# Moving the copy of "the value rows one row down" from ScalarE's DMA queue to SyncE's, as one 127-row copy in place of a 112-row and a 15-row one, in a streaming encoder layer

## The chip, the cores and the metric

One Trainium2 chip, one NeuronCore of it. The metric is the time of one launch on the device in microseconds. Three runs of the kernel before gave 1590.04, 1589.07 and 1586.15 us; their median, 1589.07 us, is the time before.

## The reference

One layer of a hybrid encoder over 2048 prompt rows (with 16 learned rows ahead of them) and 32 sample rows of width 1024. Each row is normalised and projected to queries, keys and values of three mixers and to a gate; the mixers' outputs are gated, projected back and added to the input. What matters here is the second mixer, stick-breaking attention, and the third, a gated delta rule over blocks of 64 rows:

```
u = rmsnorm(h) @ w_in                      # split into qa ka va qb kb vb xc ac bc z
o_a = sliding-window attention(qa, ka, va)
w[q, k] = exp(log_beta[q, k] + sum over later visible keys of log_keep)     # B
o_b = w @ vb
o_c = gated delta rule(silu(conv(xc)), gates(ac, bc))                       # C
h = h + rmsnorm((concat(o_a, o_b, o_c) * silu(z)) @ w_out)
```

The kernel writes the weights w of B as differences of a running product. It therefore multiplies that product not with the rows of vb but with the difference of each row and the one before it, which is what this change touches.

## The kernel before

Rows lie in 17 tiles of 128 (`TILES`), 2176 columns in all (`T`), six column blocks of 384 (`NB`). The layer is a chain of stages, each of them one block of programs, one for each engine; a stage begins when every engine has ended the one before:

- `rows_and_conv` computes the rows `vrow` (values of A and B and the gates) and the convolved inputs of C, which it stores to the scratch tensor `cv`.
- `delta_net` (L854) runs the gated delta rule, tile by tile in the loop over `m`: 18 passes, each with five levels of a triangular inverse (`invert`, L1109), each level a ping-pong between TensorE, ScalarE and VectorE.
- `window_attention`, `stick_breaking` and `output` follow.

Since the delta rule alone would leave TensorE waiting, both first stages weave a `SideProjection` (L734) into it: the projection of 17 tiles of weights by the six column blocks, 102 units of 8 pieces of 3 matmuls. Eight units are done in `rows_and_conv` (`begun` is 8); the others in `delta_net`, where `POINTS` (L910) says how many pieces TensorE does at each of the 13 points of a pass (8, 5, then 4 and 1 five times, then 4). The life of a unit `n`:

- TensorE makes it (`products`, L780) in one of two PSUM buffers `acc`, so unit `n` waits until unit `n - 2` is `staged`.
- ScalarE copies it to one of two SBUF buffers `side_stage` (`keep`, L808, the copy at L813). That copy waits for the store of unit `n - 2`:

```
if n >= 2:
    act.wait_ge(self.stored[n % 2], 16 * (n // 2))
```

- SyncE stores it (`store`, L837, issued at L841). Ahead of the first store of the stage, SyncE loads the weights of tiles 6 and 7 (`load`, L834). All this is in `transfers` (L843), which is the whole of SyncE's program in the stage.

GpSimd issues the loads of the projection's rows (`load_rows`, L825). ScalarE issues the loads of the convolved tiles (`load_tile`, L1161 and L1162), two tiles in flight, and the stores of C's outputs. In ScalarE's program `keep_beside` places a unit's copy between the copies that the inverse waits for: in `keep_turned(m, l)` it stands ahead of the copy `xh` at L1147, without which TensorE's `level_x` can't go on.

The shifted rows: `vprev[r, m]` is row `r - 1` of tile `m` of `vrow` (its 256 columns of B, 1 KB), and for `r = 0` the last row of tile `m - 1`. It is filled by DMA from `vrow`, on the chip from SBUF to SBUF, at `m == 0` of ScalarE's program (`previous_rows`). GpSimd subtracts from pass 4 on, two tiles in each pass (`value_differences`, L940). In the stage `stick_breaking`, SyncE does the same for 128 of the 256 cached rows with one copy of 127 rows of 1 KB each from HBM (L1726), behind which it issues other transfers of the start of that stage:

```
sp.dma_start(vcprev[1:P, 0, :], old[0:P - 1, :]).then_inc(cache_in, 16)
```

Of the kernel before, what the change touches and what calls it, by code (L numbers as in the profile page):

```python
# [23 lines left out]
P = 128  # L24
# [8 lines left out]
TILES = -(-(SROW + NSAMP) // P)  # L33
T = TILES * P
LAST = TILES - 1
# [61 lines left out]
def stream_layer(nc, io):  # L97
    top = ExitStack()
    with top:
# [8 lines left out]
        def sb(name, shape, dt=F32, st=top):  # L108
            return st.enter_context(nc.sbuf_tensor(fresh(name), shape, dt))
# [4 lines left out]
        def sem(name, st):  # L114
            return nc.alloc_semaphore(name=fresh(name))
# [7 lines left out]
        vrow = sb("vrow", [P, TILES, RV], st=mixers)  # L123

        bcols = slice(VAW, VAW + VBW)
# [728 lines left out]
        def delta_net(cx, side, begun):  # L854
# [6 lines left out]
            with ExitStack() as st:  # L861
# [17 lines left out]
                vprev = sb("vprev", [P, TILES, VBW], st=st)  # L879
                prev_in, diff_done, first_zero = (sem(n, st) for n in ("prev_in", "diff_done", "first_zero"))  # L880
# [46 lines left out]
                with nc.Block() as block:  # L927
                    @block.sync
                    def _(sp):
                        side.transfers(sp, begun)  # L930

                    @block.gpsimd
                    def _(pool):
                        def triangle_gates(m):
                            if m:
                                pool.wait_ge(dec_ready, m)
                            pool.tensor_tensor(tg[:, :, :], wide(cf[:, C_CTRI:C_CTRI + CH], 4),
                                               cx["g"][:, m, :].unsqueeze(2).to_broadcast([P, 4, CH]), ALU.mult).then_inc(tg_ready, 1)

                        def value_differences(tiles_):  # L940
                            for m in tiles_:
                                if m == 0:
                                    pool.wait_ge(prev_in, 48)
                                    pool.wait_ge(first_zero, 1)
                                pool.tensor_tensor(vrow[:, m, bcols], vprev[:, m, :], vrow[:, m, bcols], ALU.subtract).then_inc(diff_done, 1)

                        pool.memset(vprev[0:1, 0, :], 0.0).then_inc(first_zero, 1)
                        pool.dma_start(onorm[:, :], io["onorm_c"].to_broadcast([P, HD])).then_inc(onorm_in, 16)
                        triangle_gates(0)
                        for step, end in enumerate(side.step_end):  # L950
                            if end <= begun:
                                side.load_rows(pool, step)
                        for m in range(TILES + 1):
                            if m < TILES:
                                pool.wait_ge(at_ready, 4 * m + 4)
                                for l in range(LEVELS):
                                    if m and l:
                                        pool.wait_ge(y_ready, NL * (m - 1) + l)
                                    elif m:
                                        pool.wait_ge(xt0_ready, m)  # L960
                                    pool.tensor_tensor(atl[:, l], at[:, :, :], wide(lvl(l), 4), ALU.mult).then_inc(level, 1)  # L961
                                if m + 1 < TILES:
                                    triangle_gates(m + 1)
                            for step in steps_done(m, range(0, 7)):
                                side.load_rows(pool, step)
                            if m:
                                pool.wait_ge(o_rstd, m)
                                pool.tensor_tensor(osq[:, :, :], oo[:, :, :], ors[:, :].unsqueeze(2).to_broadcast([P, 4, HD]),  # L968
                                                   ALU.mult).then_inc(o_scaled, 1)
                                if m == 1:  # L970
                                    pool.wait_ge(onorm_in, 16)
                                else:
                                    pool.wait_ge(ot_ready, m - 1)
                                pool.wait_ge(o_scaled, m)
                                pool.tensor_tensor(oo[:, :, :], osq[:, :, :], wide(onorm[:, :], 4), ALU.mult).then_inc(o_normed, 1)
                            for step in steps_done(m, range(7, len(POINTS))):
                                side.load_rows(pool, step)
                            if m >= 4:
                                value_differences(range(2 * (m - 4), min(2 * (m - 3), TILES)))
                        for a, name in enumerate(("p_c_ssm", "s_c_ssm")):  # L980
                            pool.wait_ge(state_ready, 2 * (2 * TILES - 1) + 2 * a)
                            for par in range(2):
                                pool.dma_start(io[name][0, 0].rearrange("(a b) k v -> b k a v", b=2)[par],
                                               S[par * CH:par * CH + CH, a]).then_inc(out_done, 16)
                        pool.wait_ge(out_done, 64)
# [157 lines left out]
                    def _(act):  # L1143
# [17 lines left out]
                            act.dma_start(qk_ring[:, m % 3], cv[0:4, :, cols(m)].rearrange("k p t -> p k t")).then_inc(tile_in, 16)  # L1161
                            act.dma_start(v_ring[:, m % 2], cv[4:6, :, cols(m)].rearrange("k p t -> p k t")).then_inc(tile_in, 16)  # L1162

                        def previous_rows():
                            for to in (slice(1, 113), slice(113, P)):
                                act.dma_start(vprev[to, :, :], vrow[to.start - 1:to.stop - 1, :, bcols]).then_inc(prev_in, 16)
                            act.dma_start(vprev[0:1, 1:TILES, :], vrow[P - 1:P, 0:LAST, bcols]).then_inc(prev_in, 16)

                        act.preload_act_table_set(LN_EXP)
                        load_tile(0)  # L1170
                        for m in range(TILES + 1):
                            if m < TILES:
                                act.wait_ge(dec_ready, m + 1)
                                if m:
                                    act.wait_ge(at_ready, 4 * m)
                                    act.wait_ge(qk_ready, m)
                                for h in range(4):
                                    act.activation(dec[:, h, :], b_dec[:, h, :], ACT.Exp, bias=cx["ngc"][:, m, h:h + 1]).then_inc(dec_done, 1)
                                act.wait_ge(rows_ready, m + 1)
                                if m >= 2:  # L1180
                                    act.wait_ge(r_ready, 8 * (m - 1))
                                act.activation(vr[:, m % 2], b_dr[:, 2:4, :].rearrange("p a (b v) -> p (a b) v", b=2), ACT.Copy).then_inc(v_kept, 1)
                                if m + 1 < TILES:
                                    load_tile(m + 1)
                                if m == 0:
                                    previous_rows()
                                keep_beside(m, (0, 1))
                                for l in range(1, 5):
                                    keep_turned(m, l)
                            else:  # L1190
                                keep_beside(m, range(len(POINTS)))
                            if m:
                                act.wait_ge(o_rss, m)
                                act.activation(oln[:, :], oss[:, :], ACT.Ln, bias=eps, scale=1.0 / HD).then_inc(o_ln, 1)
                                act.wait_ge(o_ln, m)
                                act.activation(ors[:, :], oln[:, :], ACT.Exp, scale=-0.5).then_inc(o_rstd, 1)  # L1196
                            if m < TILES:
                                keep_turned(m, 5)
                                keep_beside(m, (12,))
                            if m:  # L1200
                                act.wait_ge(ot_ready, m)
                                if m >= 2:
                                    act.wait_ge(o_stored, 16 * (m - 1))
                                act.activation(o_stage, b_ot.rearrange("p (a t) -> p a t", a=2), ACT.Copy).then_inc(ot_kept, 1)
                                act.wait_ge(ot_kept, m)
                                act.dma_start(mix[6:8, :, cols(m - 1)].rearrange("k p t -> p k t"), o_stage).then_inc(o_stored, 16)
# [985 lines left out]
```

## Time and profile before

| | |
|---|---|
| median of three runs | 1589.07 us (1586.15 to 1590.04) |
| the profiled execution's own time | 1590.04 us |
| its span, first to last instruction | 1588.4 us |
| granted TensorE clock, mean | 0.961 of full speed |
| TensorE busy | 1457.9 us, 92% of the span |
| VectorE, ScalarE, GpSimd busy | 799.5, 709.7 and 389.0 us |

The profile's times are counted from the span's first instruction. 1.6 us of the execution lie outside the span. `delta_net` takes from 311 to some 800 us of it. A DMA shows twice: the time that the engine spent on issuing it (marked with a q behind the engine, as ACTq), and the time from issue to landing. The DMA share is the mean over 16 DMA engines, so that 0.0625 is one engine at work.

### The profile page before, as it was taken

To read this page: it belongs to the slowest core of one execution; us is meant where nothing else is said; L and a number is where in the kernel's file an instruction comes from. 1 tells how busy PE (TensorE), PEld (TensorE's weight loads), DVE (VectorE), ACT (ScalarE), POOL (GpSimd) and SP (SyncE) were. 2 spreads that over 40 slices of the span, in tenths; PEclk is the share of its full clock that TensorE was granted. 3 is DMA by queue.
4 is the path that set the end of the run, shared out by engine and by line. 5 is a ranking of instruction groups with operands and counts; after the bars stand their busy time and mean duration, and the time that the engine had idled before them with its cause. 6 is when DMAs were issued, how large, how long until landed. Compare 5 with 4: busy or idle time off the path is not lost. (4 is left out here: it accounts for less than half of the span.)

```text
span 1588.4 us, 31497 instructions
## 1 busy us (share of the span) xinstructions
PE 1457.9 (92%) x12700; PEld 1202.3 (76%) x12700; DVE 799.5 (50%) x1546; ACT 709.7 (45%) x1494; POOL 389.0 (24%) x364
## 2 busy tenths in 40 slices
PE   6999997789999999999999969977999999599996
PEld 5999996679888888888898845544656666477775
DVE  5656667213334333335333247766877786443341
ACT  4477776411122112122211146653656666556663
POOL 0022322213211223322231025540000000255462
PEclk9999998889999999999999979998999999799998
DMA  8554436285334233512447041122000005556551
GB/s 253 165 144 149 123 109 167 85 216 146 91 110 110 84 106 106 151 58 78 113 132 197 34 161 54 54 70 88 1 15 15 1 2 175 155 158 206 158 166 53
DMA packets 201571, 177.06 MB, mean 111 GB/s; under 512 B 30098, under 2 KB 187223, under 8 KB 201431
## 3 DMA queue, kind: packets, MB, share of 16 engines
q1 hardware_dynamic: 152729, 117.53, 25.0%
q0 software_dynamic: 28256, 46.42, 10.5%
q10 hardware_dynamic: 20446, 11.14, 2.7%
q8 instruction: 100, 1.64, 0.4%
q14 instruction: 40, 0.33, 0.1%
HBM read 107.60 MB, written 65.59 MB: 109 GB/s over the span
## 5 line engine op out<-in xcount | busy, mean ns | idle before, releaser
L794 PE MATMUL acc<-side_rows,side_w 128*128 128x384 f32 (+2 forms) x2448 | 459.3, 336 | 8.4 <-ACT side_stage L813 7.0
L794 PEld LDWEIGHTS acc<-side_rows,side_w 128*128 128x128 f32 x2448 | 394.5, 192 | 26.0 <-issue 7.1
L1909 DVE TENSOR_TENSOR_SCAN prod<-keepb,prod 128x512 f32<-128x512 f32 (+4 forms) x184 | 195.6, 1105 | 60.5 <-ACT keepb L1856 59.3
L686 PE MATMUL acc<-side_rows,side_w 128*128 128x384 f32 (+1 forms) x864 | 150.8, 332 | 0.5 <-ACT raw L422 0.5
L686 PEld LDWEIGHTS acc<-side_rows,side_w 128*128 128x128 f32 x864 | 143.7, 190 | 2.8 <-issue 1.2
L1240 DVE COPY base<-b_two 128x256 f32<-128x256 f32 x85 | 36.1, 425 | 209.9 <-PE b_two L1034 209.9
L813 ACT ACTIVATE side_stage<-acc 128x384 f32<-128x384 f32 (+2 forms) x102 | 46.8, 461 | 204.6 <-PE acc L794 187.2
L2023 PE MATMUL b_y<-whi,mhi 128*128 128x512 f32 x272 | 110.4, 406 | 29.5 <-DVE mlo L2076 29.5
L1856 ACT ACTIVATE keepb<-b_z 128x1024 f32<-128x1024 f32 (+4 forms) x92 | 82.0, 891 | 112.1 <-PE b_z L1776 67.6
L2023 PE MATMUL b_y<-wlo,mhi 128*128 128x512 f32 x272 | 109.3, 402 | 0.0
L2023 PE MATMUL b_y<-whi,mlo 128*128 128x512 f32 x272 | 109.1, 401 | 0.0
L1793 PEld LDWEIGHTS b_w<-cf,prod 128*128 128x128 f32 (+1 forms) x624 | 66.3, 141 | 42.9 <-DVE prod L1909 34.9
L1147 ACT ACTIVATE base<-b_dr 128x256 f32<-128x256 f32 x85 | 32.6, 383 | 145.5 <-PE b_dr L1026 145.5
L1776 PE MATMUL b_z<-reg 64*128 64x512 f32 (+3 forms) x360 | 91.8, 587 | 4.5 <-PEq L2135 4.5
L1809 PE MATMUL b_o<-wt,vrow 128*64 128x128 f32 x1224 | 86.9, 280 | 9.7 <-DVE reg L1916 6.9
L968 POOL TENSOR_TENSOR base<-base,ors 128x256 f32<-128x256 f32 x17 | 10.4, 613 | 335.1 <-ACT ors L1196 335.1
L961 POOL TENSOR_TENSOR base<-base,cf 128x256 f32<-128x256 f32 x102 | 72.5, 744 | 80.5 <-DVE base L1221 80.5
L1870 ACT ACTIVATE wt<-b_w 128x512 f32<-128x512 f32 (+5 forms) x188 | 87.4, 519 | 1.7 <-PE b_w L1793 1.2
L1793 PE MATMUL b_w<-cf,prod 128*128 128x128 f32 (+1 forms) x624 | 86.4, 278 | 0.0
L2023 PEld LDWEIGHTS b_y<-whi,mhi 128*128 128x128 f32 x272 | 53.0, 195 | 42.8 <-DVE mlo L2076 21.4
L1809 PEld LDWEIGHTS b_o<-wt,vrow 128*64 128x64 f32 x1224 | 65.7, 136 | 25.6 <-issue 14.7
L1545 POOL TENSOR_TENSOR pr<-pr,rd 128x1024 f32<-128x1024 f32 (+2 forms) x36 | 65.2, 1811 | 71.7 <-ACT pr L1519 52.7
(231 smaller groups left out, 2434.5 us busy)
## 6 DMA issues: line engine op xcount, KB each, us to landing
side_rows<-hs_scratch POOLq DMA_DIRECT2D x16, 1536.0 KB, 10.4
hs_scratch<-side_rows SPq DMA_DIRECT2D x34, 512.0 KB, 4.7
mixed<-mix_scratch SPq DMA_DIRECT2D x17, 512.0 KB, 6.5
gates<-sz_scratch SPq DMA_DIRECT2D x17, 512.0 KB, 8.0
side_rows<-hs_scratch POOLq DMA_DIRECT2D x6, 1344.0 KB, 10.5
base<-in_x_prompt SPq DMA_DIRECT2D x15, 512.0 KB
xres<-in_x_prompt SPq DMA_DIRECT2D x15, 512.0 KB
out_y_prompt<-yy POOLq DMA_DIRECT2D x15, 512.0 KB, 6.4
```

The source lines that it names most:

```text
L686: last = pe.matmul(acc[:, u % 2, 0:w], side.w[:, c, w_, k, :], h_[:, b % 2, k, 0:w], start=(k == 0 and p == 0), stop=(k == KT - 1 and p == 2))
L794: last = pe.matmul(self.acc[:, n % 2, 0:width], w[:, w_part, k, :], rows[:, row_part, k, 0:width], start=(k == 0 and i == 0), stop=(k == K ...
L813: act.activation(self.stage[:, n % 2, 0:width], self.acc[:, n % 2, 0:width], ACT.Copy).then_inc(self.staged, 1)
L961: pool.tensor_tensor(atl[:, l], at[:, :, :], wide(lvl(l), 4), ALU.mult).then_inc(level, 1)
L1545: pool.tensor_tensor(x, x, rd[0:R, n % 4, :].unsqueeze(2).to_broadcast([R, AG, K]), ALU.mult).then_inc(normed, 1)
L1776: last = pe.matmul(b_z[0:R, s % 2, hh, 0:nk], reg[half, QS + a, q0:q0 + R], reg[half, KS + a, k0:k0 + nk], start=True, stop=not masks, ski ...
L1793: last = pe.transpose(b_w[0:kn, hh, t, 0:R], prod[0:R, hh, c0 + at:c0 + at + kn], ident[0:R, 0:R])
L1809: last = pe.matmul(b_o[hh * CH:hh * CH + CH, 0:R], v, wt[part, s % 2, hh, t, 0:R], start=(first and t == 0), stop=(last_ and t == len(head ...
L1856: act.activation(keepb[0:R, s % 2, :, 0:nk], b_z[0:R, s % 2, :, 0:nk], ACT.Sigmoid, scale=-SCALE).then_inc(keep_ready, 1)
L1870: keep_weights(act, s - 2, hh, lambda o, i: act.activation(o, i, ACT.Copy))
L1909: dve.tensor_tensor_scan(prod[0:R, hh, c0:c0 + nk][:, ::-1], kv, kv, prod[0:R, hh, c0 + nk:c0 + nk + 1], ALU.mult, ALU.bypass).then_inc(pr ...
L2023: last = pe.matmul(b_y[:, s, cols], m_[:, s, k, :], w_[:, k, cols], start=(k == 0 and p == 0), stop=(k == KT - 1 and p == 2))
```

## The change

The copies to `vprev` leave ScalarE's program, where they stood behind the loads of tile 1 at `m == 0`, and stand at the head of SyncE's program for `delta_net`, ahead of `transfers`. The copy of rows 1 to 127, before in two parts of 112 and 15 rows, is one copy of 127 rows. The one for row 0 is as it was. GpSimd's wait counts 32 instead of 48.

```
                     @block.sync
                     def _(sp):
+                        sp.dma_start(vprev[1:P, :, :], vrow[0:P - 1, :, bcols]).then_inc(prev_in, 16)
+                        sp.dma_start(vprev[0:1, 1:TILES, :], vrow[P - 1:P, 0:LAST, bcols]).then_inc(prev_in, 16)
                         side.transfers(sp, begun)
...
                                 if m == 0:
-                                    pool.wait_ge(prev_in, 48)
+                                    pool.wait_ge(prev_in, 32)
                                     pool.wait_ge(first_zero, 1)
...
-                        def previous_rows():
-                            for to in (slice(1, 113), slice(113, P)):
-                                act.dma_start(vprev[to, :, :], vrow[to.start - 1:to.stop - 1, :, bcols]).then_inc(prev_in, 16)
-                            act.dma_start(vprev[0:1, 1:TILES, :], vrow[P - 1:P, 0:LAST, bcols]).then_inc(prev_in, 16)
...
                                 if m + 1 < TILES:
                                     load_tile(m + 1)
-                                if m == 0:
-                                    previous_rows()
                                 keep_beside(m, (0, 1))
```

## Rows read from the trace of the kernel before

**Rows 1.** The page's first part: span; busy time, share, instructions of TensorE.
```profile
span 1588.4 us, 31497 instructions
PE 1457.9 (92%) x12700; PEld 1202.3 (76%) x12700; DVE 799.5 (50%) x1546; ACT 709.7 (45%) x1494; POOL 389.0 (24%) x364
```
**Rows 2.** Busy time by stretch (stretch, length, PE, PEld, DVE, ACT, POOL; clock, DMA share, GB/s).
```profile
311.00:343.00 32.00, 21.00 (x162) 18.29 (x163) 3.84 (x12) 4.24 (x10) 8.06 (x12) 0.79 0.97 230
343.00:400.00 57.00, 57.00 (x649) 50.96 (x648) 18.79 (x58) 11.05 (x31) 14.87 (x20) 1.00 0.58 160
...
700.00:770.00 70.00, 68.39 (x944) 60.77 (x942) 33.63 (x95) 19.37 (x51) 23.74 (x32) 1.00 0.26 71
```
**Rows 3.** Timeline 300 to 345 us: start, length, engine, line, operation [idle before, releaser].
```profile
311.96 1.03 SPq L834 DMA_DIRECT2D base<-in_w_in  x2
...
319.40 1.13 PE L1012 MATMUL b_two<-qk_ring 64*64 64x128 f32 x16 [4.94 <-DMA v_ring<-cv_scratch]
...
328.31 4.25 ACTq L1166 DMA_DIRECT2D vprev<-vrow  x2
...
332.59 1.56 ACTq L1167 DMA_DIRECT2D vprev<-vrow  x1
334.25 0.87 ACT L813 ACTIVATE side_stage<-acc 128x384 f32<-128x384 f32 x2 [6.53 <-issue]
334.77 9.60 SPq L841 DMA_DIRECT2D uT_scratch<-side_stage  x3
...
334.80 1.15 PE L794 MATMUL acc<-side_rows,side_w 128*128 128x384 f32 x3 [3.32 <-ACT side_stage L813]
...
343.53 0.49 ACT L813 ACTIVATE side_stage<-acc 128x384 f32<-128x384 f32 x1 [1.85 <-PE acc L794]
```
**Rows 4.** The tile vprev: its reader (ns min/median/max, first and last start).
```profile
L945 POOL TENSOR_TENSOR vrow<-vprev,vrow x17: 726/738/1727, 491.4 to 757.0; 128x256 f32<-128x256 f32 x17
...
L1166 ACTq DMA_DIRECT2D vprev<-vrow x2: 768/2108/3449, 328.3 to 329.1; - x2
```
**Rows 5.** DMA issues 300 to 360 us: count, KB each, us to landing.
```profile
side_rows<-hs_scratch POOLq DMA_DIRECT2D x2, 1536.0 KB, 10.3
...
vprev<-vrow ACTq DMA_DIRECT2D x1, 1904.0 KB, 10.9
```
**Rows 6.** DMA traffic 313 to 328 us.
```profile
DMA packets 4991, 4.24 MB, mean 283 GB/s; under 512 B 111, under 2 KB 4974, under 8 KB 4990
```
**Rows 7.** SyncE's queue at the start of the stage stick_breaking.
```profile
1069.03 0.25 SPq L1726 DMA_DIRECT2D vcprev<-in_cache_b_v  x1
1069.32 2.32 SPq L1727 DMA_DIRECT2D vcprev<-in_cache_b_v  x1
...
1073.78 1.43 SPq L1735 DMA_DIRECT2D reg<-uT_scratch  x1
```
**Rows 8.** Stretches with transfers alone or nearly so (columns as in the second group).
```profile
1073.00:1074.20 1.20, 0.00 (x0) 0.00 (x0) 0.00 (x0) 0.00 (x0) 0.00 (x0) 0.50 0.07 24
1079.50:1082.00 2.50, 2.46 (x12) 1.71 (x14) 1.31 (x3) 0.25 (x1) 0.00 (x0) 0.50 0.07 25
329.20:330.20 1.00, 1.00 (x8) 1.00 (x7) 0.00 (x0) 0.00 (x0) 0.00 (x0) 1.00 1.05 320
330.20:334.00 3.80, 1.28 (x8) 0.96 (x6) 0.00 (x0) 0.00 (x0) 0.00 (x0) 1.00 1.07 257
```
**Rows 9.** DMA of 1069 to 1082, of 1079 to 1083 and packets of 1079.5 to 1082 us.
```profile
reg<-uT_scratch SPq DMA_DIRECT2D x1, 512.0 KB, 9.5
...
reg<-uT_scratch SPq DMA_DIRECT2D x1, 512.0 KB, 3.9
...
DMA packets 32, 0.06 MB, mean 25 GB/s; under 512 B 1, under 2 KB 1, under 8 KB 32
```
**Rows 10.** TensorE's clock after it stood idle (columns as in the second group).
```profile
320.00:322.00 2.00, 2.00 (x17) 1.67 (x10) 1.19 (x5) 0.00 (x0) 0.46 (x1) 0.50 1.58 385
...
324.00:326.00 2.00, 2.00 (x11) 2.00 (x10) 0.00 (x0) 0.00 (x0) 2.00 (x4) 0.80 1.54 362
```

More of the change, by code:

```diff
@@ L929, in _ @@
                     def _(sp):
+                        sp.dma_start(vprev[1:P, :, :], vrow[0:P - 1, :, bcols]).then_inc(prev_in, 16)
+                        sp.dma_start(vprev[0:1, 1:TILES, :], vrow[P - 1:P, 0:LAST, bcols]).then_inc(prev_in, 16)
                         side.transfers(sp, begun)
@@ L942, in value_differences @@
                                 if m == 0:
-                                    pool.wait_ge(prev_in, 48)
+                                    pool.wait_ge(prev_in, 32)
                                     pool.wait_ge(first_zero, 1)
@@ L1162, in load_tile @@
                             act.dma_start(v_ring[:, m % 2], cv[4:6, :, cols(m)].rearrange("k p t -> p k t")).then_inc(tile_in, 16)
[L1164 to L1167, printed above, removed]
                         act.preload_act_table_set(LN_EXP)
@@ L1184, in _ @@
                                     load_tile(m + 1)
-                                if m == 0:
-                                    previous_rows()
                                 keep_beside(m, (0, 1))
```

## The prediction

> **What bounds the kernel now.** I read the page's first part, then the busy time by stretch of the stage that the change touches, then the timeline of its first 34 us, then the transfers. The first part shows TensorE busy for 92% of the span [rows 1]. The table by stretch says how this stands in `delta_net`: from 343 us on TensorE has no gap (57.00 of 57.00 us, and still 68.39 of 70.00 us near the end), with the full clock, while VectorE, ScalarE and GpSimd have room; only the first 32 us are ragged, 21.00 us busy and a clock of 0.79 [rows 2]. So a stop of TensorE in this stage isn't made up later: there is no slack on TensorE to win it back from, and the stage ends later by the whole of it. A gain can come only out of those first 32 us, since the copy to `vprev` lies there and its reader starts at 491.4 us [rows 4].
>
> What the timeline shows of the three copies: ScalarE spends 4.25 and 1.56 us, 328.31 to 334.15 us, on issuing them; its next work, the copies of units 8 and 9, begins at 334.25 us, and TensorE stood 3.32 us for that [rows 3]. SyncE has nothing to do between 313.0 us and 334.77 us, the store of unit 8 [rows 3].
>
> **What the change removes.** 5.8 us of issuing on ScalarE. TensorE's wait of 3.3 us goes with them. After that gap TensorE's clock is reduced (part of the 0.79 up to 343 us [rows 2]), so some 1 us more may come back. That is worth 3 to 4 us, if nothing takes its place.
>
> **What it adds: a copy of 127 rows.** Each row is 17 pieces of 1 KB, 2159 in all, 2.21 MB. The 112-row copy moved 1904 KB and landed in 10.9 us [rows 5]; at 320 and 257 GB/s with a DMA share of 1.05 and 1.07, all 16 DMA engines shared it [rows 8]. For 127 rows there is another row to read. In `stick_breaking` SyncE issues a 127-row copy of 1 KB rows at 1069.03 us [rows 7]. Between 1073.0 and 1074.2 us the DMA share is 0.07, the rate 24 GB/s [rows 8]: one engine of 16 is at work, the others stand, though 128-row copies issued around it have long gone through. Then comes the sequel: 1079.5 to 1082.0 us again share 0.07 and 25 GB/s, now in packets of 2 KB (32 packets, 0.06 MB) [rows 8, 9]. Those can't be the cached rows, which are 1 KB; they are one engine's part of the transfers issued behind them. The 512 KB load at L1735, issued at 1073.78 us, took 9.5 us, the like one shortly after 3.9 us [rows 7, 9]. I read it so: a copy of 127 rows goes to one DMA engine alone, and a later transfer of the same queue, spread over all 16, isn't complete until that engine has worked through what lay ahead of it.
>
> The Trainium skill (DMA: Bandwidth & Descriptors, section "Why a DMA increments its semaphore by 16 and not by 1") says the same of a copy: its engine count is the largest number up to 16 that divides its outermost size, which makes it 1 for 127 partitions. By that rule the sum is the one below; the same page's fit for one transfer (section "Anatomy of one DMA", 2.0 us plus bytes by 436 GB/s) would price 2.21 MB at an estimated 7.1 us, for a copy on all engines, and then the sum would be the gain of the third rival. The rows just named side with the first.
>
> **How long that one engine is busy.** The trace has no copy from SBUF to SBUF on one engine, so I bound it. From below: the single engine's 25 GB/s [rows 8], 1024 B in 41 ns, 88.4 us for 2159 pieces; the same engine can hardly be faster with both ends in SBUF, as all 16 together reach 385 GB/s from HBM [rows 10], 24 each. From above: 257 GB/s over 16 engines, the SBUF-to-SBUF copies as they ran together [rows 8], 16.1 GB/s each, 64 ns, 137 us. The other stretch, 320 GB/s, gives 51 ns. A single engine has the ports to itself for most of this time, so I take 44 ns, near the lone engine's row: 95.0 us. The same engine must also move its part of all else: 4.24 MB went from 313 to 328 us [rows 6], a sixteenth is 0.265 MB, at 25 GB/s 10.6 us. This holds the weights of tiles 6 and 7, the projection's rows and ScalarE's tiles. The one-row copy for row 0 (16 KB) and the parts of the first stores are below 1 us.
>
> **What waits for it.** SyncE's order is now: 127-row copy, row 0, weights of tiles 6 and 7, store of unit 8, store of unit 9. The weights are needed only once tiles 0 to 5 are through. The stores are needed at once: ScalarE's copy of unit 10, at 343.53 us before [rows 3], waits for the store of unit 8, and behind it in ScalarE's program stands the copy `xh` of level 3, which TensorE's `level_x` waits for. So TensorE stops some 2 us later. In numbers: the copy starts moving at about 313.5 us (issued at 312 in place of the weight loads of L834, which were issued at 311.96 [rows 3]); 313.5 + 95.0 + 10.6 + 0.5 for the stores' part, and 1.6 us to the semaphore, gives 421 us for the store of unit 8. Against 343.5 us that is a stop of 77.7 us. Everything up to 343 us lies under it: the 3 to 4 us won on ScalarE are won inside the wait and give nothing, and the later landing of ScalarE's tile 0 (before, TensorE waited 4.94 us for it [rows 3]) costs nothing. When TensorE resumes, its clock is at half: 0.50 at 320 us and 0.80 from 324 to 326 us after the idle start of the stage [rows 10], so some 5 us run slow, of which the kernel before had a part too (0.79 to 343 us). I add 1.5 us; the transposes done ahead during the stop give about as much back. Issue time on SyncE is under the same stop: L1727 took 2.32 us right behind the 127-row copy, which itself took 0.25 [rows 7], so the row 0 copy may be held long, but whatever is held on SyncE was to wait for the same DMA engine.
>
> GpSimd's differences start at 491.4 us before [rows 4], later by the same shift; the copy has landed by then. Its wait count of 32 costs nothing.
>
> The sum: 1590.04 us (the profiled execution; 1588.4 us of span and 1.6 us around it) + 78 = 1668 us. That execution is 1 us above the median of the three runs, which is less than I can tell.
>
> **The rivals.**
>
> 1. The hold reaches ScalarE's queue too (chance 0.08). The second copy of L1166 took 3.4 us to issue where the first took 0.8 [rows 4]: issuing waits for what was issued before. If the long copy on SyncE held ScalarE's loads of tile 0 as well, TensorE would stop at 314 us and do its work of 319.4 to 343.5 us after the stop. Then 418 us takes the place of 319.4, 98.6 us, 1689 us. Against it: at 311.96 and 311.98 us both queues issued side by side in about half a microsecond each; that was with light copies.
>
> 2. The one engine is much slower (0.10): 64 ns for each piece, 137 us, a stop of 120 us, 1710 us. For it: the 257 GB/s of the same kind of copy. Against it: those had 16 engines on the ports, and from 113 up 15 rows lying together.
>
> 3. The copy is spread and only moved (0.06). If it took all 16 engines it would be through by 325 us, on a queue that was idle, and ScalarE's 5.8 us would count: TensorE's 3.3 us come back. But 2.21 MB would join 313 to 328 us, where the DMA share is above 1 already; landing behind it, tile 0 for `kq` and the rows come later by up to 2.21 MB at 257 GB/s over three queues, some 3 us. Net 0 to 4 us won: 1588 us, not slower. It is decided by the number of engines that a 127-row copy takes, which the stretch at 1073 us puts at one.
>
> 4. One engine, but what is behind it isn't held (0.04): stores issued later would complete on their own and the copy would have until 491 us. Time 1586 to 1589 us. The 9.5 us at L1735 speaks against it.
>
> The rest, 0.72, is the forecast.
>
> **How the numbers follow.** 1668 us is the forecast with 44 ns. With 41 ns it is 1661 us, and if the sixteenth of the other traffic falls partly under the gaps of the long copy, 8 us less: 1653 us. The upper bound of the copy gives 1710 us, and the first rival lies inside. The range 1653 to 1711 us leaves out rivals 3 and 4 and a little more at both ends, under 2 in 10. A measurement of this kernel can tell about 0.3%, 4.8 us, from no change. Slower: 0.72 + 0.08 + 0.10 = 0.90, rounded to 0.91 as rival 4 could cost a little. Rivals 3 and 4 give mostly "within 0.3%", 0.06, and 0.03 for a gain above that, which would take both the whole 3.3 us and the clock.
>
> **What the changed kernel's profile would show.** Right: SyncE's 127-row issue at the head of the stage; a DMA share near 0.06 and 21 to 25 GB/s for some 80 us from about 325 us; the store of unit 8 landing at some 420 us, 80 us or more after its issue or issued late; ScalarE idle ahead of the copy of unit 10 until then, released by a DMA; TensorE with one gap of 70 to 80 us and about no other new one; the stretches behind it as before, moved. ScalarE's gap of 5.8 us gone. Rival 1 shows as a gap that starts at 314 us, with `qk_ring` or `v_ring` landing after 400 us; rival 2 as a rate of 16 GB/s; rivals 3 and 4 as no gap. I am wrong altogether if the 0.07 at 1073 us was something else than the 127-row copy, such as a 31-row one that SyncE issues three transfers later: then a spread 127-row copy would leave only rival 3.

## The result and the profile after

The changed kernel takes 1675.34 us (median of four timed runs, 1673.42 to 1680.12; the profiled execution, at 1671.62 us, is another one), the one before beside it 1588.61 us: a ratio of 1.0552, 95% interval 1.0526 to 1.0579, 87 us slower. 1668 us was forecast, with 1653 to 1711 us as the range.

The page's first part, with the slices of TensorE, its clock and the DMA:

```profile
span 1670.0 us, 31496 instructions
PE 1452.1 (87%) x12700; PEld 1196.8 (72%) x12700; DVE 801.6 (48%) x1546; ACT 709.8 (43%) x1494; POOL 388.2 (23%) x364
PE   6999996800799999999999996996999999599996
PEclk9999999855899999999999997997999999799998
```

TensorE is busy for as long as before (1452 against 1458 us [rows 1]); two slices, 334 to 417 us, are empty. The busy time by stretch has the same thing in numbers. The stretches are those of [rows 2]; the second has become an empty one, and the full one comes 87 us later:

```profile
343.00:430.00 87.00, 0.12 (x4) 0.12 (x8) 0.00 (x0) 0.77 (x2) 0.00 (x0) 0.50 0.12 37
430.00:487.00 57.00, 57.00 (x648) 50.89 (x648) 18.96 (x58) 10.56 (x30) 14.87 (x20) 0.97 0.58 160
...
786.00:856.00 70.00, 68.39 (x942) 60.98 (x940) 34.45 (x98) 18.82 (x50) 22.73 (x30) 1.00 0.33 93
```

The timeline of SyncE's queue tells why. Its lines answer to those of ScalarE's queue in [rows 3]:

```profile
309.15 0.84 SPq L930 DMA_DIRECT2D vprev<-vrow  x1
310.04 106.98 SPq L931 DMA_DIRECT2D vprev<-vrow  x1
417.07 2.99 SPq L834 DMA_DIRECT2D base<-in_w_in  x2
420.11 28.79 SPq L841 DMA_DIRECT2D uT_scratch<-side_stage  x6
```

The 127-row copy itself was issued in 0.84 us. The little one for row 0 behind it took 106.98 us to issue. Until 417 us SyncE did nothing else, and the store of unit 8 went out at 420.11 us, where before it was at 334.77 us. ScalarE's timeline shows who stood for it:

```profile
331.91 0.38 ACT L1149 ACTIVATE base<-b_dr 128x256 f32<-128x256 f32 x1 [3.62 <-PE b_dr L1028]
429.06 0.49 ACT L813 ACTIVATE side_stage<-acc 128x384 f32<-128x384 f32 x1 [96.77 <-DMA uT_scratch<-side_stage]
429.45 0.38 ACT L1149 ACTIVATE base<-b_dr 128x256 f32<-128x256 f32 x1
```

That is the copy of unit 10, released by a DMA, and behind it in ScalarE's program the `xh` copy. TensorE's wait for that `xh` stands in the waits in one piece (us in total, times, longest):

```profile
PE b_two L1047 <- ACT base L1149: 92.9, 1, 92.9
```

And the stretch in the midst of the stop, columns as in [rows 8]:

```profile
345.00:410.00 65.00, 0.00 (x0) 0.00 (x0) 0.00 (x0) 0.00 (x0) 0.00 (x0) 0.50 0.07 22
```

A share of 0.07 and 22 GB/s: one DMA engine of 16 works, and nothing else on the core does.

**The sum of it.** The stage started at 309.15 us here and at 311.95 us before, which the change can't have caused, as it lies in the stage ahead, so I count from the stage's start. The copy of unit 10 came 119.9 us after it, before 31.6 us [rows 3]: 88.3 us later. It was ready to go after 23.1 us (429.06 - 96.77 - 309.15), 8.4 us earlier than before. The last difference of GpSimd starts 529.9 us after the stage's start, before 445.1 us [rows 4]: 84.8 us.

```profile
L947 POOL TENSOR_TENSOR vrow<-vprev,vrow x17: 726/737/1727, 576.3 to 839.0; 128x256 f32<-128x256 f32 x17
```

Some 3 us of the shift went in between: the kernel before had a stretch with a clock of 0.88 behind its first difference, this one at the same place had 1.00. The run with 112 and 15 rows on SyncE's queue and the one with the weights first, both described below, had 0.93 there. I take it for chance; no run was made to show it.

```profile
491.00:515.00 24.00, 22.42 (x205) 20.17 (x204) 9.25 (x23) 7.04 (x15) 6.78 (x10) 0.88 0.45 114
```

```profile
576.00:600.00 24.00, 22.42 (x256) 20.17 (x255) 10.88 (x28) 7.06 (x15) 6.68 (x10) 1.00 0.47 122
```

(The first is of the kernel before, the second of the changed one.)

### The profile page after: what moved, and what is told of

The parts are those of the page before. It is cut to its first block and busy times, and to the rows that moved or that the text cites. A ratio compares the mean times of both kernels' runs of the same rounds, so it can differ in the third digit from the quotient of the medians.

```text
span 1670.0 us, 31496 instructions
## 1 busy us (share of the span) xinstructions
PE 1452.1 (87%) x12700; PEld 1196.8 (72%) x12700; DVE 801.6 (48%) x1546; ACT 709.8 (43%) x1494; POOL 388.2 (23%) x364
## 5 line engine op out<-in xcount | busy, mean ns | idle before, releaser
L794 PE MATMUL acc<-side_rows,side_w 128*128 128x384 f32 (+2 forms) x2448 | 454.5, 333 | 5.6 <-ACT side_stage L813 3.7
L1047 PE MATMUL b_two<-base 64*64 64x64 f32 x1360 | 39.5, 231 | 94.0 <-ACT base L1149 93.7
L1047 PEld LDWEIGHTS b_two<-base 64*64 64x64 f32 x1360 | 28.1, 134 | 113.6 <-ACT base L1149 94.5
L2018 PE MATMUL b_y<-wlo,mhi 128*128 128x512 f32 x272 | 109.2, 402 | 0.0
L1253 DVE TENSOR_TENSOR base<-base,b_two 128x256 f32<-128x256 f32 x85 | 35.6, 419 | 124.5 <-PE b_two L1047 124.5
L1149 ACT ACTIVATE base<-b_dr 128x256 f32<-128x256 f32 x85 | 32.6, 383 | 141.5 <-PE b_dr L1028 141.5
## 6 DMA issues: line engine op xcount, KB each, us to landing
side_rows<-hs_scratch POOLq DMA_DIRECT2D x16, 1536.0 KB, 10.3
side_rows<-hs_scratch POOLq DMA_DIRECT2D x6, 1344.0 KB, 10.6
```

Of the source, the lines that this page charges most:

```text
L794: last = pe.matmul(self.acc[:, n % 2, 0:width], w[:, w_part, k, :], rows[:, row_part, k, 0:width], start=(k == 0 and i == 0), stop=(k == K ...
L1047: last = pe.matmul(b_x[part(c), b, a], k_, m_, start=True, stop=True)
L2018: last = pe.matmul(b_y[:, s, cols], m_[:, s, k, :], w_[:, k, cols], start=(k == 0 and p == 0), stop=(k == KT - 1 and p == 2))
```

## The experiments

All ratios are to runs of the kernel before on the same chip. Each run adapts the counts that engines wait for to its number of copies; the cuts of code leave that out.

**The shape and the place, one at a time.** The first run keeps the new place and takes the old shape:

```
-sp.dma_start(vprev[1:P, :, :], vrow[0:P - 1, :, bcols]).then_inc(prev_in, 16)
+for to in (slice(1, 113), slice(113, P)):
+    sp.dma_start(vprev[to, :, :], vrow[to.start - 1:to.stop - 1, :, bcols]).then_inc(prev_in, 16)
```

> The changed kernel, but rows 1 to 127 copied as 112 and 15 rows, so only the place and the queue are changed. My theory (all of the cost comes from the 127-row shape, which takes one DMA engine): the copies are through some 15 us after the stage starts, SyncE is never held for long, no stop ahead of the copy of unit 10, and the 5.8 us of issuing leave ScalarE: 1580 to 1588 us, 0 to 8 us faster than before. Rival (the place or SyncE's queue costs, since 2.2 MB stand ahead of weights and stores): a stop remains, over 1600 us.

Measured: 1584.41 us, ratio 0.9968 (0.9957 to 0.9979). The second keeps the old place and takes the new shape:

```
-for to in (slice(1, 113), slice(113, P)):
-    act.dma_start(vprev[to, :, :], vrow[to.start - 1:to.stop - 1, :, bcols]).then_inc(prev_in, 16)
+act.dma_start(vprev[1:P, :, :], vrow[0:P - 1, :, bcols]).then_inc(prev_in, 16)
```

> The kernel before, but with one 127-row copy at the old place in ScalarE's program, so only the shape is changed. My theory: one DMA engine, 105 us of copy; ScalarE's issue of the copy behind it is held from about 329 to 435 us, so ScalarE stops ahead of units 8 and 9 and TensorE at 331.5 us: some 100 us slower than before, 1690 us. Rival (what costs is that SyncE's stores are queued behind the copy): on ScalarE's queue the copy leaves them free, under 1600 us.

Measured: 1688.74 us, ratio 1.0625 (1.0608 to 1.0641). Both times are as my theory had them, and both rivals fell. The second run's rows of the tile `vprev`:

```profile
L1165 ACTq DMA_DIRECT2D vprev<-vrow x1: 1318/1318/1318, 327.7 to 327.7; - x1
L1166 ACTq DMA_DIRECT2D vprev<-vrow x1: 104716/104716/104716, 329.1 to 329.1; - x1
```

So the change has two parts of opposite sign. The move is worth 5 us; the merged shape costs some 90 us on SyncE's queue and 99 us on ScalarE's, where the hold begins before units 8 and 9 are kept. In the first run a remnant of the same wait is left: ScalarE waited for the store of unit 8, which landed 11.0 us after its issue, behind the copies and the weights.

```profile
341.45 0.49 ACT L813 ACTIVATE side_stage<-acc 128x384 f32<-128x384 f32 x1 [4.27 <-DMA uT_scratch<-side_stage]
```

**How many engines.** Other row counts, both on SyncE's queue at the changed kernel's place: `slice(1, 123), slice(123, P)` and `slice(1, 125), slice(125, P)`.

> The changed kernel, but with 122 and 5 rows in place of 127. My theory (the number of engines is the largest up to 16 that divides the rows): 122 rows go to 2 engines, 1037 pieces each, the hold halves to some 53 us, and the store of unit 8 lands 66 us after the stage's start where the copy of unit 10 was due after 23 to 32: 1620 to 1630 us, DMA share 0.13 and some 45 GB/s in the stop. Rival (a count of rows that isn't a multiple of 16 goes to one engine): 1670 us as with 127 rows.

> As the run before it, with 124 and 3 rows. My theory: 4 engines, 527 pieces each, a hold of some 27 us, the store of unit 8 about 40 us after the stage's start: a stop of about 10 to 15 us, of which the time won on ScalarE covers a part: 1590 to 1600 us. Rival (one engine for every such count): 1670 us.

Measured: 1623.51 us (ratio 1.0226, 1.0207 to 1.0244) with 122 rows, 1614.88 us (1.0158, 1.0142 to 1.0174) with 124. What matters in the traces is a stretch inside each stop, first of 122, then of 124 rows:

```profile
340.00:365.00 25.00, 0.00 (x0) 0.00 (x0) 0.00 (x0) 0.00 (x0) 0.00 (x0) 0.55 0.13 45
```

```profile
345.00:354.00 9.00, 0.00 (x0) 0.00 (x0) 0.00 (x0) 0.00 (x0) 0.00 (x0) 0.62 0.28 62
```

and the row for the two copies of each, with the time that the second took to issue as the largest:

```profile
L931 SPq DMA_DIRECT2D vprev<-vrow x2: 847/28435/56023, 309.9 to 310.8; - x2
```

```profile
L931 SPq DMA_DIRECT2D vprev<-vrow x2: 857/20025/39193, 314.5 to 315.4; - x2
```

122 = 2 x 61 shows a share of 0.13, two engines, 45 GB/s, and a hold of 56 us in place of 107. That is the forecast, and it refutes the rival, one engine for every count that isn't a multiple of 16. 124 = 4 x 31 shows 0.28, four engines and a little, but only 62 GB/s; its hold is 39 us, not 27, ScalarE waited 32.6 us, and the time missed my 1590 to 1600 us by 15 us. The engine count came as expected, the rate for each didn't: 15.5 GB/s on average in place of 22. The single packets of the trace show how. With one and with two engines every piece in these stretches took 45 to 55 ns. With four, 230 of 549 still did, and most of the others took 75 to 110 ns. Why, no run here settles.

The Trainium skill (DMA: Bandwidth & Descriptors, section "Why a DMA increments its semaphore by 16 and not by 1") has the count as the largest divisor up to 16 of the outermost size. The shares at 127, 122 and 124 rows, 0.07, 0.13 and 0.28, agree with it.

**What the hold holds.** As the run on ScalarE's queue, with the two copies in the other order, so that ScalarE has nothing to issue until the next pass:

```
+act.dma_start(vprev[0:1, 1:TILES, :], vrow[P - 1:P, 0:LAST, bcols]).then_inc(prev_in, 16)
 act.dma_start(vprev[1:P, :, :], vrow[0:P - 1, :, bcols]).then_inc(prev_in, 16)
-act.dma_start(vprev[0:1, 1:TILES, :], vrow[P - 1:P, 0:LAST, bcols]).then_inc(prev_in, 16)
```

> As the run with the 127-row copy on ScalarE's queue, but issued behind the row 0 copy, so that ScalarE has no transfer to issue until tile 2 in the next pass, some 25 to 30 us later. If the hold is of the issuing queue at its next issue (theory), ScalarE and SyncE's stores go on until then and the stop starts near 360 us: 20 to 30 us less than in that run, 1660 to 1670 us. If the one busy engine holds the transfers of the other queues too (rival), ScalarE stops ahead of unit 10 at 343 us for the store of unit 8: 1680 us or more.

Measured: 1667.51 us, ratio 1.0488 (1.0473 to 1.0503). ScalarE's timeline:

```profile
338.89 0.49 ACT L813 ACTIVATE side_stage<-acc 128x384 f32<-128x384 f32 x1 [1.85 <-PE acc L794]
...
357.48 81.23 ACTq L1161 DMA_DIRECT2D qk_ring<-cv_scratch  x1
438.75 1.42 ACTq L1162 DMA_DIRECT2D v_ring<-cv_scratch  x1
440.27 0.79 ACT L813 ACTIVATE side_stage<-acc 128x336 f32<-128x336 f32 x2 [82.41 <-issue]
```

Unit 10 was kept without a stop, so the store of unit 8 on SyncE's queue had landed though the one engine was busy with ScalarE's copy. The stop begins where ScalarE next issues a transfer, here the load of another tile. So it is the issuing queue that is held. The others go on, but slower: the two loads of 1536 KB of projection rows on GpSimd's queue took 17.0 us to land in this run, before 10.3 us [rows 5].

**The order on SyncE's queue.** The changed kernel with the weights of tiles 6 and 7 issued ahead of the 127-row copy:

> The changed kernel, but the weights of tiles 6 and 7 are issued ahead of the 127-row copy. My prediction charged 10.6 us for other traffic of the one engine at any place in the order. In the changed kernel the hold of SyncE's queue ended at 417 us and the store of unit 8 landed 12 us later. If the weights behind the hold cost those (theory now), the stop shortens by 8 to 10 us, to some 87 us, 1665 to 1668 us. If the place of the weights doesn't matter, 1675 us as before.

Measured: 1674.20 us, ratio 1.0526 (1.0511 to 1.0542), not told apart from the changed kernel. Both sides missed in part: the time is the second's, but the place of the weights does matter a little. Counted from the stage's start (311.74 us), the copy of unit 10 came after 116.5 us in place of 119.9: the weights' place is worth 3.5 us there, not 8 to 10, and 1 us at the end of the stage. The hold was as long:

```profile
313.71 107.94 SPq L933 DMA_DIRECT2D vprev<-vrow  x1
421.69 43.79 SPq L841 DMA_DIRECT2D uT_scratch<-side_stage  x9
```

and the store issued at once behind it still took until 428.1 us to land, 6.4 us. When the queue is released, the one engine still has the end of the copy before it: its last piece moved at 427.1 us, and the stretch shortly before that still has a share of 0.07.

```profile
425.00:427.00 2.00, 0.00 (x0) 0.00 (x0) 0.00 (x0) 0.00 (x0) 0.00 (x0) 0.50 0.07 23
```

**Better places for the copies of 112 and 15 rows.** Behind the weights and a wait for ScalarE's tile 0 (`sp.wait_ge(tile_in, 32)`):

> The 112-row and 15-row copies on SyncE, behind the weights of tiles 6 and 7 and a wait until ScalarE's tile 0 has landed. In the run with 112 and 15 rows at the head of the queue, the store of unit 8 landed 11 us after its issue and ScalarE waited 4.3 us for it. My theory: with the copies started some 7 us into the stage they are through before the store of unit 8, and tile 0 comes no later than before: 1578 to 1584 us. Rival: the copies now collide with tile 1 and the stores of units 8 and 9, and nothing is won over that run, 1584 us or more.

Measured: 1585.09 us, ratio 0.9969 (0.9958 to 0.9980). The rival held: the store of unit 8 is late as before (4.17 us of waiting), and nothing is won over the head of the queue. Then in four groups of tiles between the stores, where TensorE has no gap and the transfers have room (row 0 goes in the same groups):

```
+def previous_rows(n):
+    if n not in (12, 16, 20, 24):
+        return
+    t0 = (n - 12) // 4 * 4
+    t1 = t0 + 4 if n < 24 else TILES
+    for to in (slice(1, 113), slice(113, P)):
+        sp.dma_start(vprev[to, t0:t1, :], vrow[to.start - 1:to.stop - 1, t0:t1, bcols]).then_inc(prev_in, 16)
...
                 for n in range(first, self.units):
                     self.store(sp, n)
+                    beside(n)
```

> 112-row and 15-row copies on SyncE in four groups of tiles, issued behind the stores of units 12, 16, 20 and 24, so that nothing of them lies in the first 32 us of the stage. Theory: the start of the stage is bound by transfers and by ScalarE's issue; without either it gains the 8 us seen ahead of unit 10 in the changed kernel and loses no store: 1578 to 1582 us. Rival: the groups delay stores in a stretch where TensorE has no slack, and it is 1585 us or more.

Measured: 1584.66 us, ratio 0.9966 (0.9953 to 0.9979). That is above the 1578 to 1582 us that I had expected, and not told apart from either of the two other places. No store was late, and unit 10 came 26.5 us after the stage's start in place of 31.6; but I had expected the 23.1 us at which it was ready in the changed kernel. Where the other 3 us were became a question of its own, below.

**The same fault elsewhere.** The stage `stick_breaking` has a 127-row copy of its own (L1726) and a 31-row one (L1730). Split, on top of the groups:

```
-sp.dma_start(vcprev[1:P, 0, :], old[0:P - 1, :]).then_inc(cache_in, 16)
+for to in (slice(1, 113), slice(113, P)):
+    sp.dma_start(vcprev[to, 0, :], old[to.start - 1:to.stop - 1, :]).then_inc(cache_in, 16)
...
-sp.dma_start(dnew[SP0 + 1:SP0 + NSAMP, :], sample[0:NSAMP - 1, :]).then_inc(cache_in, 16)
+for to in (slice(1, 17), slice(17, NSAMP)):
+    sp.dma_start(dnew[SP0 + to.start:SP0 + to.stop, :], sample[to.start - 1:to.stop - 1, :]).then_inc(cache_in, 16)
```

> The copies in four groups behind the stores, as in the run before that had them, and the two odd-sized copies at the start of stick_breaking split as well: its 127 cached rows as 112 and 15, its 31 sample rows as 16 and 15. In the kernel before, one DMA engine was still at work on its part of later transfers until 1083 us, and TensorE waited 8.2 us up to 1079.5 us for the last of these copies. My theory: that wait shortens by 4 to 6 us, so this is 3 to 6 us faster than the groups alone, 1578 to 1582 us. Rival: the wait is bound by something else, the 1 MB of results issued behind or the issue time of SyncE, which has two more transfers to issue, and the time is 1584 us as with the groups alone.

Measured: 1578.06 us, ratio 0.9925 (0.9907 to 0.9943). The groups alone, beside it on the same chip:

> The groups alone once more, on the same chip, to compare the run beside it with: 1584 us. In the theory and in the rival alike.

Measured: 1583.45 us, ratio 0.9964 (0.9955 to 0.9974). TensorE's wait for the last of these copies, with the groups alone and then with the split:

```profile
PE b_w L1840 <- DMA dnew<-out_s_b_v: 8.2, 1, 8.2
```

```profile
1068.92 1.12 PE L1842 MATMUL b_w<-cf,kc 128*128 128x128 f32 x4 [1.69 <-DMA dnew<-out_s_b_v]
```

6.5 us less waiting, 5.4 us in the time. The 127-row and the 31-row copy were split together, so the run doesn't say what each of them is worth.

**The missing 3 us.** On top of both, the weights of tiles 6 and 7 go behind the stores of units 10 and 11:

```
-                for t in range(2):
-                    self.load(sp, self.first_size + t)
                 for n in range(first, self.units):
                     self.store(sp, n)
+                    if n in (first + 2, first + 3):
+                        self.load(sp, self.first_size + n - first - 2)
```

> As the run with the groups and the split copies of stick_breaking (1578 us), but with the weights of tiles 6 and 7 issued behind the stores of units 10 and 11 and not at the head of the stage. In the changed kernel these weights were held back with SyncE's queue, TensorE went on from tile 0 5.9 us after the stage's start and unit 10 was ready 8.4 us earlier than in the kernel before; with the groups alone, where the weights came at the head as ever, it was only 5.1 us earlier. Theory: the missing 3 us are the weights' traffic beside tile 0: 1574 to 1576 us. Rival: the 3 us come from something else, or the weights now delay stores by as much: 1578 us.

Measured: 1574.28 us, ratio 0.9898 (0.9882 to 0.9915), the fastest of all. The run without this edit was made on another chip, and its interval (0.9907 to 0.9943) overlaps with this one, so the gain is read better from the traces: unit 10 and the last difference of GpSimd both come 3.5 us earlier, counted from the stage's start. Tile 0 comes earlier (TensorE waited 1.62 us for it, before 4.94 us [rows 3]), and unit 10 is kept 23.15 us after the stage's start at 313.67 us, the changed kernel's 23.1:

```profile
317.79 1.13 PE L1023 MATMUL b_two<-qk_ring 64*64 64x128 f32 x16 [1.62 <-DMA v_ring<-cv_scratch]
...
336.82 0.49 ACT L813 ACTIVATE side_stage<-acc 128x384 f32<-128x384 f32 x1 [1.85 <-PE acc L794]
```

## Why the prediction was right, and where it was off

- **One engine for a copy of 127 rows, read from another copy's row.** Right: a share of 0.07 in the stop, and the shape alone costs it at either place (the runs with 112 and 15 rows on SyncE's queue, and 127 on ScalarE's).
- **The time of the copy.** Nearly right. 95.0 us for 2159 pieces of 44 ns were charged. Alone, between 345 and 410 us, the engine moved 1416 packets (row below), 46 ns each, 2 ns above what was taken, 4 us in all. The choice of a value near the lone engine's row (41 ns) and not near that of the 16 engines (64 ns) was right. Two readings behind it were loose. The 41 ns are from the stretch of 2 KB packets; the one with 1 KB packets, 24 GB/s [rows 8], gives 43 ns. And the stretch of 320 GB/s [rows 8] isn't the copy: its 616 packets hold 0.32 MB, some 520 B each, so they are mostly ScalarE's loads of tile 1. The estimate didn't use it.

```profile
q1 hardware_dynamic: 1416, 1.45, 6.7%
```

- **What lies behind it.** The chain was right: store of unit 8, copy of unit 10, `xh`, TensorE. So was the step that whatever is held on SyncE was to wait for the same engine anyway. The packets of the trace leave no gap up to the store: the last piece of the copy moves at 424.3 us, then come the one engine's 128 packets of the weights, 512 B each, up to 427.9 us (the row is of that stretch), then its part of the store, up to 428.5 us.

```profile
427.00:427.90 0.90, 0.00 (x0) 0.00 (x0) 0.00 (x0) 0.00 (x0) 0.00 (x0) 0.50 0.07 19
```

- **The sum of that engine's work.** Too small. 421.2 us was forecast for a stage that starts at 312 us, 109.2 us after it; 119.9 us was measured, 10.7 us more. 4 us are the pieces, as said. Some 6 us are the term for other transfers, 10.6 us, taken from their bytes at 25 GB/s; they cost some 16 us. 9 us of these lie before 330 us: in 18 us only 201 pieces moved (row below, of 309 to 330 us), which need 9 us by themselves. 4 us lie between 330 and 345 us and beside the last 130 pieces, 3.5 us are the weights behind the copy. Packets of 512 B went at 19 GB/s, not 25 (row above), and pieces took longer while other transfers ran. The last 1 us is made up of a later first piece, the row 0 copy and a semaphore that was quicker than I had it. The run with the weights first agrees: its last piece moved 115.3 us after the stage's start, here 115.2, and its store had no weights ahead of it.

```profile
q1 hardware_dynamic: 201, 0.21, 4.0%
```

- **The gain on ScalarE gives nothing.** Right, it lay in the stop. Its size was too small: 3 to 4 us were counted, 8.4 us were ready. Some 5 are ScalarE's issue and what follows from it, 3 are the weights' traffic, which the held queue kept away from tile 0. For the same reason tile 0 was not later, as I had said, but earlier (TensorE waited 2.85 us, before 4.94 us [rows 3]).

```profile
315.04 1.13 PE L1014 MATMUL b_two<-qk_ring 64*64 64x128 f32 x16 [2.85 <-DMA v_ring<-cv_scratch]
```

- **No slack on TensorE to win it back.** Right: 87.7 us of shift at GpSimd's first difference, 84.8 at the last, and the 3 us between are the lower clock of the kernel before in one stretch.
- **The clock on resuming.** 1.5 us were added. The 57 us from 430 us ran at 0.97, 1.7 us lost.
- **The rivals.** The first (ScalarE's queue held too) fell: its loads were issued in 0.41 and 0.53 us at 309 us and landed. The second's rate showed up only with four engines. The third's premise was tried by itself and gave 1584.4 us where I had 1588. The fourth fell with the stop itself.
- **The price for all engines.** The fit of the Trainium skill that the prediction names is stated for transfers that GpSimd issues (DMA: Bandwidth & Descriptors, section "Anatomy of one DMA — SWDGE (gpsimd) path"). This copy is on SyncE's queue, and the 112-row copy, on all engines, took 10.9 us [rows 5]. The sum doesn't use the fit.

Against the profiled execution, 1671.62 us, the sum of 1668 us is 3.6 us short: 10.6 us too little at unit 10 (88.3 against 77.7), against which stand 3.5 us between unit 10 and the end of the stage, 2.8 us by which the stage started earlier, 0.4 us behind it and 0.3 us of rounding. That the sum came so near is in part luck: it was 10.6 us short where the mechanism acts, and 6.3 us of that were covered by the clock of the kernel before and by the earlier start of the stage, which the mechanism doesn't explain. The median of the runs is 3.7 us above that execution, within their spread of 1671.62 to 1680.12 us.

## What to carry to other kernels

Look at the outermost size of each DMA before merging two: 127 rows as 112 and 15 is one instruction more and 90 us less here. A DMA share of 0.06 to 0.07 in a stretch where all wait is the sign of it, and it can be found in the trace of a kernel before anyone has put such a copy on a path that matters. What it costs is read at the next transfer that the same queue has to issue, and behind that at all the queue's work. Once the shape was right, the place on SyncE's queue made no difference that could be measured: ratios of 0.9968 at the head, 0.9969 behind tile 0, 0.9966 and 0.9964 in groups between stores.

## What the runs showed that was not expected

- A queue can hold its issuer for most of a transfer: 106.98 us for a 16 KB copy behind 2159 pieces on one engine, 56.0 us behind 1037 on each of two. ScalarE, when it issues, computes nothing meanwhile (81.23 us in the run with the 127-row copy last). The hold doesn't last until the copy has ended: some 130 pieces were left in the changed kernel and in the run with the weights first, 108 and 118 in the two on ScalarE's queue.
- Two engines moved 45 GB/s, twice one engine's 22; four moved 62, with most pieces at 75 to 110 ns and the rest at 45 to 55. The cause is open.
- One MB of weights that nobody needs yet, issued at the stage's head, costs some 3.5 us in the trace (1578.06 against 1574.28 us in the time, on different chips), by arriving beside what TensorE waits for.
